# A tenth place for expert weights, with large transfers moved off GpSimd's queue

### What is the reference?

```python
x = x + gt1 * mixer(h)                       # attention, mLSTM with its states C and n, gates
h = rmsnorm(x, g_norm2) * (1 + sc2) + sh2
logits = h @ w_router + b_router             # 320 tokens, 32 experts
topv, topi = top_k(logits, 4); w = softmax(topv)
for e in range(32):                          # w_gu 1024 x 2048, w_down 1024 x 1024
    gu = h[tokens of e] @ w_gu[e] + b_gu[e]
    gate, up = min(gu[:, :1024], 7), clip(gu[:, 1024:], -7, 7)
    act = (up + 1) * gate * sigmoid(1.702 * gate)
    out[tokens of e] += w * (act @ w_down[e] + b_down[e])
y = rmsnorm(x + gt2 * out, g_final)
```

### What does the change do?

A place of 16 KB per partition, `tenth`, is added, and the expert units go to place n mod 10. Unit 0 goes to it as soon as the sync engine comes to the slot that holds C; units 1 to 8 take the places that 0 to 7 had, shifted by one, and unit 9 the one that waits for `h2`. The loop over experts covers five experts in place of three, so that places repeat with it. The room comes from GpSimd's descriptor memory, now 1,024 bytes, and from 64 words of `hmT`. The C stores move from GpSimd's to the sync engine's queue, the gate columns and the router to ScalarE's, each with a semaphore of its own.

```diff
-FURTHER = 3
+FURTHER = 4
 PLACES = RING + FURTHER
-PERIOD = 3
+PERIOD = 5
...
-        hmT_wide = sb("hmT", [P, H * NT + 64])
+        hmT_wide = sb("hmT", [P, H * NT])
...
+        tenth = sb("tenth", [P, UNIT])
...
-        OPEN = REGION + KT * NT - FURTHER * UNIT
+        OPEN = REGION + KT * NT - (FURTHER - 1) * UNIT
...
-        wT = hmT_wide[:, 384:384 + NT]
+        wT = rstd[:]
...
-        place_slot = [order[0], None, None] + order[1:] + [None]
+        place_slot = [None, order[0], None, None] + order[1:] + [None]
...
-                at = OPEN + UNIT * i
-                places.append((region[:, at:at + UNIT], further_landed[i], 0))
+                at = OPEN + UNIT * (i - 1)
+                places.append((region[:, at:at + UNIT] if i else tenth[:], further_landed[i], 0))
...
+            act.wait_ge(k_stored, 96)
+            with nc.allow_non_contiguous_dma(reason="eight gate columns"):
+                act.dma_start(w_if, W_IN.rearrange("(k p) c -> p k c", p=P)[:, :, 3584:3592])\
+                    .then_inc(gates_in, 16)
...
             act.wait_ge(hm_ready, 1)
+            act.dma_start(w_rt, I["w_router"].rearrange("(k p) e -> p k e", p=P)).then_inc(router_in, 16)
...
-            with nc.allow_non_contiguous_dma(reason="eight gate columns"):
-                pool.dma_start(w_if, W_IN.rearrange("(k p) c -> p k c", p=P)[:, :, 3584:3592])\
-                    .then_inc(mrows_in, 16)
...
-            pool.wait_ge(c_ready, H)
-            pool.dma_start(O["C_prompt"].rearrange("h d e -> d h e"), C_p).then_inc(state_out, 16)
-            pool.dma_start(O["C_sample"].rearrange("b h d e -> d (b h) e"), unit(("C", 0), 32))\
-                .then_inc(state_out, 16)
...
-            pool.wait_ge(state_out, 96)
+            pool.wait_ge(state_out, 64)
+            pool.wait_ge(c_out, 32)
...
-            pool.dma_start(w_rt, I["w_router"].rearrange("(k p) e -> p k e", p=P)).then_inc(moe_in, 16)
...
                     if freed == ("C", 0):
-                        sp.wait_ge(state_out, 96)
+                        expert_unit(slice(0, 1), 0, 0)
+                        sp.wait_ge(c_ready, H)
+                        sp.dma_start(O["C_prompt"].rearrange("h d e -> d h e"), C_p).then_inc(c_out, 16)
+                        sp.dma_start(O["C_sample"].rearrange("b h d e -> d (b h) e"), unit(("C", 0), 32))\
+                            .then_inc(c_out, 16)
+                        sp.wait_ge(state_out, 64)
+                        sp.wait_ge(c_out, 32)
...
             for n, slot in enumerate(place_slot):
+                if n == 0:
+                    continue
                 if slot is not None:
                     sp.wait_ge(*last_use[freed_by[slot]])
-                elif n == 1:
+                elif n == 2:
                     sp.wait_ge(hm_ready, 1)
...
                         if i < FURTHER:
-                            sp.wait_ge(unit_read[i + FURTHER], before)
+                            sp.wait_ge(unit_read[i + RING - FURTHER], before)
                         else:
                             sp.wait_ge(unit_read[i - FURTHER], last)
...
-    nc = _bacc.Bacc("TRN2", target_bir_lowering=False, num_devices=1)
+    nc = _bacc.Bacc("TRN2", target_bir_lowering=False, num_devices=1, dynamic_dma_scratch_size=1024)
```

More of the change, by code:

```diff
@@ L163, in build @@
         oT = sb("oT", [P, H, NT])
-        hmT_wide = sb("hmT", [P, H * NT + 64])
-        hmT = hmT_wide[:, 0:H * NT].rearrange("p (h t) -> p h t", h=H)
+        hmT_wide = sb("hmT", [P, H * NT])
+        hmT = hmT_wide[:].rearrange("p (h t) -> p h t", h=H)
         region = sb("region", [P, REGION + KT * NT])
         hT = region[:, REGION:REGION + KT * NT].rearrange("p (k t) -> p k t", k=KT)
+        tenth = sb("tenth", [P, UNIT])
         ints = sb("ints", [1, N_INTS], I32)
@@ L337, in build @@
         weight_hot = spare[0:3 * NE, 2 * NT:2 * NT + P]
-        wT = hmT_wide[:, 384:384 + NT]
-        split_rows = hmT_wide[:, 704:704 + 2 * NT]
+        wT = rstd[:]
+        split_rows = hmT_wide[:, 640:640 + 2 * NT]
         split_f32 = split_rows[0:3 * NE, :]
         x1_sq += [hmT_wide[:, 0:NT], hmT_wide[:, NT:2 * NT], last_sq]
-        route_const = hmT_wide[:, 704:704 + n_const - n_route]
+        route_const = hmT_wide[:, 640:640 + n_const - n_route]
         assert n_const - n_route <= 2 * NT
@@ L381, in build @@
         mrows_in = sem("mrows_in")
+        gates_in = sem("gates_in")
+        router_in = sem("router_in")
+        c_out = sem("c_out")
         moe_in = sem("moe_in")
@@ L556, in build @@
                 i = next(further)
-                at = OPEN + UNIT * i
-                places.append((region[:, at:at + UNIT], further_landed[i], 0))
+                at = OPEN + UNIT * (i - 1)
+                places.append((region[:, at:at + UNIT] if i else tenth[:], further_landed[i], 0))
             else:
                 places.append((ring[:, slot, :], unit_landed[slot], count[slot]))
-        last_units = RING * (NE - 2) + 3
+        last_units = RING * (NE - 2) + 2
         fin_words = places[last_units % PLACES][0]
@@ L957, in _ @@
             feature_major("qm", "qm", ALLB)
-            pe.wait_ge(mrows_in, 48)
+            pe.wait_ge(mrows_in, 32)
+            pe.wait_ge(gates_in, 16)
             out = claim(pe, ALLB, "gates")
@@ L1092, in sum_squares2 @@
                 return last
-            pe.wait_ge(moe_in, 64)
+            pe.wait_ge(moe_in, 48)
+            pe.wait_ge(router_in, 16)
             out = claim(pe, (6,), "shift_logits")
@@ L1648, in _ @@
             dve.wait_ge(*own(region_m))
-            dve.wait_ge(mrows_in, 48)
+            dve.wait_ge(mrows_in, 32)
             dve.wait_ge(*full("gates"))
@@ L1885, in _ @@
                 if m == 0:
-                    dve.wait_ge(moe_in, 64)
+                    dve.wait_ge(moe_in, 48)
                     dve.wait_ge(*full("shift_logits"))
@@ L2609, in _, with send_unit, expert_unit @@
             sp.dma_start(ints[0:1, 0:64], I["page_table"]).then_inc(page_in, 16)
+            gu = I["w_gu"].rearrange("e (p c j) f -> e c p j f", c=4, j=2)
+            dn = I["w_down"].rearrange("e (p h r) f -> e h p r f", h=2, r=4)
+            def send_unit(i, expert, dst):
+                if i < 4:
+                    src = gu[expert, i].rearrange("o p j f -> p o (j f)")
+                else:
+                    src = dn[expert, i - 4].rearrange("o p r f -> p o (r f)")
+                dst = dst.rearrange("p (o f) -> p o f", o=1)
+                return sp.dma_start(dst, src)
+            def expert_unit(expert, k, i):
+                words, landed_sem, _ = place(RING * k + i)
+                send_unit(i, expert, words).then_inc(landed_sem, 16)
             for i, (name, n_dma) in enumerate(units):
```

### What did one profiled run look like?

One profiled execution on the slowest core, in us unless ns is written; L12 is line 12 of the kernel. 1 busy time (PEld: TensorE's weight loads), 2 busy tenths in 40 slices (PEclk: granted clock), 3 DMA queues, 4 the chain that ended last, 5 costly groups with the idle time before them and its releaser, 6 DMA issues.

```text
span 1490.1 us, 40389 instructions
## 1 busy us (share of the span) xinstructions
PE 1325.7 (89%) x16345; PEld 719.5 (48%) x16346; DVE 668.6 (45%) x1478; ACT 221.0 (15%) x485; POOL 65.4 (4%) x118
## 2 busy tenths in 40 slices
PE   5998989999999889999999797978877979888996
PEld 3455656466666544544444343434433434444443
DVE  2444547456542645444454343424332534443445
ACT  2135532311111110000000000000000000000002
POOL 2021410000011000000000000000000000000000
PEclk8999999999999799999999999989888999999999
DMA  9955992950294679699999999999999998998983
GB/s 327 332 173 182 365 401 95 375 192 1 64 356 189 241 311 421 256 430 429 429 429 429 428 428 427 428 429 428 429 429 429 428 428 358 430 427 345 424 341 127
DMA packets 66779, 506.36 MB, mean 340 GB/s; under 512 B 6720, under 2 KB 6984, under 8 KB 39876
## 3 DMA queue, kind: packets, MB, share of 16 engines
q1 hardware_dynamic: 59220, 482.82, 78.9%
q0 software_dynamic: 7504, 22.80, 4.6%
HBM read 500.48 MB, written 5.11 MB: 339 GB/s over the span
## 4 chain that ended last, share of the span: by engine, by line
PE 67%; DMA 24%; DVE 5%; issue 2%; ACT 1%; SPq 0%; POOL 0%; DVEq 0%; ACTq 0%
PE psum L625 63%; DMA region<-in_w_down 12%; DMA ring<-in_w_down 9%; PE psum L870 2%; DMA ring<-in_w_gu 2%; DMA ring<-in_w_ada 1%; DVE rstd L1803 1%; DVE region L1408 1%; DVE small L1593 0%; PE psum L902 0%; DVE region L1553 0%; DVE small L1557 0%; DVE ring L1811 0%; DVE region L1923 0%; ACT region L2316 0%
## 5 line engine op out<-in xcount | busy, mean ns | idle before, releaser
L625 PE MATMUL psum<-ring,cT 128*32 128x256 f32 (+1 forms) x5344 | 348.6, 406 | 65.0 <-DMA ring<-in_w_gu 47.0
L625 PEld LDWEIGHTS psum<-ring,cT 128*32 128x32 f32 x5344 | 172.8, 115 | 225.4 <-issue 75.1
L625 PE MATMUL psum<-region 128*32 128x256 f32 (+8 forms) x3402 | 254.0, 398 | 22.7 <-DMA region<-in_w_down 16.1
L2076 DVE TENSOR_TENSOR region<-region,psum 128x1280 f32<-128x1280 f32 x108 | 160.7, 1488 | 251.6 <-PE psum L625 251.6
L625 PE MATMUL psum<-ring,region 128*32 128x256 f32 (+3 forms) x2752 | 210.7, 382 | 14.2 <-DMA ring<-in_w_down 11.7
L625 PEld LDWEIGHTS psum<-region 128*32 128x32 f32 (+5 forms) x3402 | 114.9, 115 | 141.2 <-issue 75.9
L625 PE MATMUL psum<-region,ring 128*128 128x320 f32 x576 | 166.1, 445 | 0.1
L625 PEld LDWEIGHTS psum<-ring,region 128*32 128x32 f32 (+2 forms) x2752 | 110.9, 118 | 99.2 <-issue 49.2
L625 PEld LDWEIGHTS psum<-region,ring 128*128 128x128 f32 x576 | 110.2, 195 | 50.3 <-issue 9.4
L625 PE MATMUL psum<-region,cT 128*32 128x256 f32 x1952 | 120.1, 387 | 11.9 <-DMA region<-in_w_gu 11.9
L2198 ACT ACTIVATE region<-psum 128x512 f32<-128x512 f32 (+9 forms) x175 | 79.0, 457 | 317.8 <-PE psum L625 227.2
(11 more groups left out here) (372 smaller groups left out, 836.1 us busy)
## 6 DMA issues: line engine op xcount, KB each, us to landing
ring<-in_w_gu SPq DMA_DIRECT2D x95, 2048.0 KB, 21.1
region<-in_w_gu SPq DMA_DIRECT2D x33, 2048.0 KB, 27.3
ring<-in_w_down SPq DMA_DIRECT2D x32, 2048.0 KB, 20.2
region<-in_w_down SPq DMA_DIRECT2D x32, 2048.0 KB, 16.7
ring<-in_w_in SPq DMA_DIRECT2D x9, 2048.0 KB, 17.0
ring<-in_cache_k SPq DMA_DIRECT2D x64, 256.0 KB, 4.3
ring<-in_cache_v POOLq DMA_DIRECT2D x64, 256.0 KB, 5.9
ring<-in_w_ada SPq DMA_DIRECT2D x8, 2048.0 KB, 13.6
```

Source lines behind the costliest of these rows:

```text
L625: return pe.matmul(out, lhsT, rhs, start=start, stop=stop, skip_group_check=True)
L2076: dve.tensor_tensor(acc_pairs[:, r], acc_pairs[:, r], psum[:, B_SUM:B_SUM + GROUPS, 0:NT], ALU.add)\
```

### How long did it take before?

| what | value |
|---|---|
| time, median of 3 | 1488.6 us |
| the profiled execution's own time | 1491.79 us |
| its span in the profile | 1490.1 us |
| TensorE matmul busy | 1325.7 us (89%) |
| VectorE busy | 668.6 us (45%) |
| ScalarE busy | 221.0 us (15%) |
| GpSimd busy | 65.4 us (4%) |
| sync engine's and ScalarE's queue | 482.82 MB, 78.9% of 16 DMA engines |
| GpSimd's queue | 22.80 MB, 4.6% |
| chain that ended last | PE 67%, DMA 24%, DVE 5%, issue 2% |

### Did it help?

New time over old: 1.0091, so slower.

The kernel became slower. Its median is 1505.05 us (four runs, 1502.40 to 1505.22) beside 1490.22 us for the kernel before (four runs, 1488.23 to 1493.89); the ratio is 1.0091, with a 95% interval of 1.0066 to 1.0117, so 10 to 17 us. I had predicted 1474 us, 14.6 us less than the 1488.6 us that I started from.

A forecast was written before the change was run, and what follows sets the result against it. Weight transfers were taken to bound the expert stage from about 510 us, TensorE the last experts. 1488.6 - 14.7 (tenth place) - 1 (gate columns) = about 1473 us; predicted 1474 us, range 1466 to 1484.

The forecast's parts named there:

- A tenth place gives 4.9 us at each of three stops of the transfers: Expert stage: transfers idle in 600-700, 1240-1300 and 1300-1400 us; one more unit bridges each, 3 x 4.9 = 14.7 us gained.
- the waits that the prediction placed behind these stops: Expert stage: TensorE waits for a w_down unit after each stop, 26 to 32 us where shown; each ends 4.9 us earlier.
- The longer loop: Loop over experts, five in place of three: the prediction names no cost or gain for it.
- The descriptor memory was taken for a remote risk: Cached attention: one value page in flight, 47 us for each of eight sequences, near 1,730 us; slower by over 0.5%: 0.05.
- The gate columns, forecast to come about 1 us sooner: Gate columns' 2.95 us transfer in the chain: asked for by ScalarE without two GpSimd transfers ahead, about 1 us gained.
- The C stores kept their place: C stores moved to the sync engine: should keep their place in the order; no time was put on it.

### Why was the prediction wrong?

The main cause of the slower time is the shrunken descriptor memory. GpSimd loads 64 value pages for the cached attention, and with 1,024 bytes it stops, mostly for 4 to 7 us and mostly after seven or eight of them; TensorE then waits 16.3 us for values, and in the trace the first expert starts 14.7 us later. With nothing else different, nine places with 1,024 bytes took 1501.15 us and with 2,048 bytes 1488.31 us. That the forecast gain did not show against this has another cause: the loop over five experts in place of three takes back nearly all that the tenth place gives.

- **"A tenth place gives 4.9 us at each of three stops of the transfers, 14.7 us in all."** The mechanism was right, but the gain was spent at once. With all experts in one pass of the loop, the traces show ten places ahead of nine by 4.1 us behind the first stop, 8.3 behind the second and 14.7 behind the third, and by 15.5 us at the end. The steps are 4.1, 4.2 and 6.4 us and not three times 4.9, so that the sum agrees this well is partly luck. One of the waits that the prediction placed behind these stops, the one that ends at 1233.70 us, ends ahead of the second; the gain there was 4.3 us, that of the first stop alone. The timed ratios to the kernel before were 1.0091 for nine places in one pass, 1.0076 for nine places with the moved transfers and 1,024 bytes, and 1.0087 for ten places in one pass with both. By them the tenth place gives (1.0091 + 1.0076 - 1 - 1.0087) x 1491 = 12 us, with an uncertainty of several us, as three intervals enter.
- **The longer loop was no term of the sum.** This step failed. Units go to place n mod 10 with the place fixed in the code, so the loop must hold five experts and not three, and the prediction put that at nothing without a reason. A loop of three wraps in about 1 us on TensorE. With five, three wraps of 6.75 to 7.00 us lie on the chain, and the instruction queue moves 1.62 MB, not 0.57. On nine places a loop of six took 1506.98 us beside 1491.57, and one pass without any wrap still 1503.39 beside 1492.40. By the traces ten places with a loop of five need 978.2 us from the first expert to the end, nine with a loop of three 979.6: the place gives 15.5 us and the loop takes 14.1 of it back (12.3 as in one pass without a wrap, 1.8 for the step from one pass to a loop of five). On nine places the loop of six lost 17.3 us in its trace, 5.0 more than one pass.
- **The descriptor memory was taken for a remote risk, with a wrong size.** This step failed too. As a way to a slower time the prediction asked only what happens with one page of values in flight, and got about 1,730 us (its own terms, 1473 + 378 - 110, make 1,741), which looked remote. With seven pages the loss is small for each group, but TensorE takes up a sequence of eight pages every 10.3 us and gets them in 15. I should have asked how many pages fit and compared their pace with that of the loop that uses them.
- **The gate columns, forecast to come about 1 us sooner,** are out of the chain: their issue comes 0.3 us ahead of GpSimd's first transfer there, where it was 1.1 us behind it. From the last values to the gates took 256.56 - 226.01 = 30.6 us in the kernel after and 242.87 - 211.33 = 31.5 in the kernel before; but the kernel before with one pass, whose gate columns are not moved, took 28.3, so the 1 us itself is not shown. The moved transfers as a whole, with 2,048 bytes, gave a ratio of 0.9981 (0.9962 to 1.0001).
- **The C stores kept their place**, as said; the large one took 9.3 us on the sync engine's queue and 10.7 on GpSimd's. The router took 22.4 us to land on ScalarE's queue in place of 9.2, and no wait for it shows in the trace.

The sum in the traces: 14.7 us in phase one (all that comes before the experts), minus 15.5 for the place, plus 14.1 for the loop, is 13.3 us, and the spans differ by 13.2. The medians differ by 14.8 us. The 14.7 us belong to one execution: the three traces with 1,024 bytes are 14.2 to 15.1 us behind at the last values, but 9.1, 11.0 and 14.7 us at the first gather, and TensorE's granted clock from 320 to 370 us was 1.00, 0.93 and 0.90 in them. The timed 12.8 us are the better figure for the descriptor memory.

How the fetched code costs so much is in part shown. 1.44 - 0.57 = 0.87 MB more of instructions are 2.0 us at 429 GB/s, but the code without wraps loses 7.5 us up to the w_down unit that lands at 1233.70 us in the kernel before, and 12.3 us to the end. A unit counts as landed only with the last of its sixteen increments, and for that unit these came within 0.42 us in the kernel before and within 7.59 us in one pass, with the first hardly later (0.3 us). Eight of its sixteen parts came 5.7 us or more behind the first, and TensorE waits for the last one. That each fetch holds back the part whose engine it uses is my reading: a fetch packet of 16 KB took 1.06 us (mean), a weight packet of that size 0.61, but the trace names no engine for a packet. What the further 4.8 us come from stays open, and so does why the value pages pause as long as they do.

### What carries over to other kernels?

A buffer's gain is read from the stops it lets the transfers bridge, one unit for each stop, and that worked; but its price includes what its period does to the code and what its room was taken from. Before a loop is unrolled further, look at the instruction queue: a body that is fetched once and then reused can turn into one fetched in every pass, and a stream without a stop then lands later than its bytes say. Before a descriptor memory is cut, count the transfers that fit and compare the pace they allow with the loop that consumes them, not only the largest transfer.

### What did the runs show of the hardware?

- TensorE's loop stops being cheap between three and five experts. The wrap took about 1 us with three and about 7 us with five and six (6.7 to 7.6). One block of an expert is 242 matmuls, each with a weight load, so about 484 instructions: three experts are about 1,450, five about 2,420. The instruction queue moved 35 packets with 0.57 MB for three experts and 88 with 1.44 MB for thirty in straight code. So 27 more experts are 0.87 MB, 32 KB for each, and ten passes over three experts, fetched anew each time, would alone be 0.97 MB: the body of three is not fetched again. For five and six it was 97 to 99 packets with 1.59 to 1.62 MB, about 16 KB each. The Trainium skill, "Runtime: NRT & Kernel Launch", section "Instruction fetch mechanics", gives TensorE 128 KiB of instruction memory, 2,048 instructions, refilled in blocks of 16 KiB. The packets of 16 KB agree with it, and so does a change between 1,450 and 2,420 instructions. The same section calls the cost of refills mostly hidden; here it was not, with 7 us at each wrap and 12.3 us in straight code beside a weight stream at 427 GB/s.
- With the loop of three, the sixteen increments of a unit's landing came within 0.3 to 0.5 us of each other from 700 to 1300 us. With loops of five, six and thirty the spread grew from 1.7 to 1.9 us (median, 600 to 700 us) to 7.6 to 11.3 us at a unit awaited some 590 us behind the last stop, at nearly the same rate (424 to 427 GB/s in place of 428).
- After a wrap TensorE ran slower for a while: behind 7.00 us of idle time the first 32 matmuls took 3.58 us, and the same group takes 1.93 us in the kernel before, behind a wrap of 1.03 us. In the window from 1300 to 1310 us, which holds 6.75 us of such a stop, the mean granted clock was 0.70, between its two levels of 1.2 GHz (0.5) and 2.4 GHz (1.0).
- GpSimd does not go on as soon as one page has landed. In steady state it waits 6 to 7 us and then sends eight pages in a row, while a page lands 4.5 us after its issue (median).
